# Squares of the residual stream taken once over all 512 columns, and summed in two groups

## What was changed

Each tile's square is now taken once, over all 512 columns, when its second half is there, and no squares are taken in the first half. The squares use four buffers in turn (tile t and tile t+4 share one). TensorE sums them in two groups of four tiles over 512 columns: the first after tile 4 of the second half, the second after the first step of the fourth unit. `h_total` and `h_spread` stand one step later in that unit (after steps 2 and 5 instead of 1 and 4). ScalarE waits for the first group before the square of tile 4.

```diff
--- before.py
+++ after.py
@@ -382,7 +382,7 @@
 
         def squares_of(t):
 
-            return sq[:, t // 2, half(t % 2)] if t < 4 else work[:, t // 2 - 2, half(t % 2)]
+            return sq[:, t % 4, :] if t % 4 < 2 else work[:, t % 4 - 2, :]
 
         def side_of(hd):
 
@@ -399,7 +399,6 @@
 
         x_rows = [x[0, c * P:(c + 1) * P, :] for c in range(CH)]
         OPEN_X = {(0, 0): (0, 2), (0, 1): (0, 3), (0, 3): (1, 0), (0, 4): (1, 1), (0, 5): (1, 2), (0, 6): (1, 3)}
-        OPEN_SQUARES = {(0, 5): (0, 0), (1, 1): (0, 1), (1, 5): (1, 0), (1, 7): (1, 1)}
 
         block = ctx.enter_context(nc.Block())
 
@@ -447,7 +446,7 @@
                             other_rows()
                         if j == 7:
 
-                            sp.wait_ge(stat_h, 4 * L["b_in"] + 4)
+                            sp.wait_ge(stat_h, 2 * L["b_in"] + 2)
                             sp.dma_start(ws_raw[:, :, :], gm_w_s[z].rearrange("g t s -> t g s")).then_inc(ws_in, 16)
                             sp.wait_ge(a_lo_done, 2 * DT * (L["b_in"] + 1))
                             sp.dma_start(bs[:, :, :], gm_b_s[z].partition_broadcast(P)).then_inc(bs_in, 16)
@@ -541,8 +540,8 @@
                         if hf == 0 and k == 1:
                             products(0, 0, [ENTRY - 1])
                             products(0, 1, [ENTRY - 1])
-                        if k % 4 == 3:
-                            square_sums(b, hf, k // 4)
+                        if hf == 1 and k == 4:
+                            square_sums(b, 0)
                         if hf == 0 and b and k == 3:
                             f_sums(b, 1)
                         if hf == 0 and b and k == 6:
@@ -555,9 +554,11 @@
                 for k in range(DT):
                     last = product(acc[:, bank, :], w_hi[:, slot, k, :], w_lo[:, slot, k, :], a_hi[:, k, :], a_lo[:, k, :],
                                    k == 0, k == DT - 1)
-                    if k == 1:
+                    if k == 0:
+                        square_sums(b, 1)
+                    if k == 2:
                         h_total(b)
-                    if k == 4:
+                    if k == 5:
                         h_spread(b)
                 last.then_inc(unit_done, 1)
 
@@ -584,10 +585,8 @@
                             last = piece_of(c, k, w_hi, a_lo, False, k == DT - 1)
                             if k == DT - 1:
                                 last.then_inc(v_mm, 1)
-                        if b and k % 4 == 3:
-                            square_sums(b, hf, k // 4)
-                        if not b and (hf, k) in OPEN_SQUARES:
-                            square_sums(0, *OPEN_SQUARES[hf, k])
+                        if hf == 1 and k == 4:
+                            square_sums(b, 0)
                         if not b and (hf, k) in OPEN_X:
                             x_transposes(*OPEN_X[hf, k])
                         if hf == 0 and b and k == 3:
@@ -628,11 +629,11 @@
                     spread = pe.transpose(st[:, 1, c * P:(c + 1) * P], r4[:, c:c + 1].broadcast_to([P, P]), ident[:, :])
                 spread.then_inc(r_spread, 1)
 
-            def square_sums(b, hf, grp):
-
-                pe.wait_ge(h_sq, step_of(b, hf, 4 * grp + 3))
+            def square_sums(b, grp):
+
+                pe.wait_ge(h_sq, DT * b + 4 * grp + 4)
                 for j in range(4):
-                    last = pe.matmul(st[32 * j:32 * j + 32, 0, half(hf)], ones[:, 0:32], squares_of(4 * grp + j), start=grp == 0, stop=grp == 1)
+                    last = pe.matmul(st[32 * j:32 * j + 32, 0, :], ones[:, 0:32], squares_of(j), start=grp == 0, stop=grp == 1)
                 last.then_inc(stat_h, 1)
 
             def f_sums(b, hf):
@@ -1207,9 +1208,9 @@
                         act.activation(a_hi[:, t, half(hf)], h[:, t, half(hf)], ACT.Copy,
                                        scale=gain[:, gain_of(b), t:t + 1]).then_inc(a_hi_done, 1)
                         if hf:
-
-                            act.wait_ge(stat_h, 4 * b + t // 4 + 1)
-                        act.activation(squares_of(t), h[:, t, half(hf)], ACT.Square).then_inc(h_sq, 1)
+                            if t == 4:
+                                act.wait_ge(stat_h, 2 * b + 1)
+                            act.activation(squares_of(t), h[:, t, :], ACT.Square).then_inc(h_sq, 1)
                         if hf == 0:
                             if b and t == 1 and G >= 2:
                                 split_unit(n0 + 2)
@@ -1223,7 +1224,7 @@
                                 root(1)
                 if not b:
                     act.activation(r4[:, 7:8], ones[:, 0:1], ACT.Sqrt)
-                act.wait_ge(stat_h, 4 * b + 4)
+                act.wait_ge(stat_h, 2 * b + 2)
                 act.activation(work[:, 2, :], st[:, 0, :], ACT.Copy).then_inc(h_part, 1)
                 split_unit(n0 + AHEAD + 1)
                 act.wait_ge(stat_rd, 3 * b + 1)
@@ -1241,10 +1242,10 @@
                             act.activation(a_hi[:, t, half(hf)], h[:, t, half(hf)], ACT.Copy, scale=gain[:, gain_of(0), t:t + 1]).then_inc(a_hi_done, 1)
                         if hf == 0 and pair < AHEAD:
                             split_unit(pair + 1)
-                        for t in (2 * pair, 2 * pair + 1):
-                            if hf:
-                                act.wait_ge(stat_h, t // 4 + 1)
-                            act.activation(squares_of(t), h[:, t, half(hf)], ACT.Square).then_inc(h_sq, 1)
+                        for t in (2 * pair, 2 * pair + 1) if hf else ():
+                            if t == 4:
+                                act.wait_ge(stat_h, 1)
+                            act.activation(squares_of(t), h[:, t, :], ACT.Square).then_inc(h_sq, 1)
 
             def gain_of(b):
```

## The program it belongs to

```python
def rms_norm(x, g):
    x32 = x.astype(jnp.float32)
    y = x32 * lax.rsqrt(jnp.mean(x32 * x32, axis=-1, keepdims=True) + RMS_EPS)
    return (y * g.astype(jnp.float32)).astype(x.dtype)

def reference(x, positions, norm_g, ...):
    h = x
    for i in range(DEPTH):                      # 4 layers
        kind, j = i % N_MIXERS, i // N_MIXERS   # gMLP, attention, retention, gMLP
        a = rms_norm(h, norm_g[i, 0])
        m = ...                                 # the token mixer of this layer on a
        h = h + rms_norm(m, norm_g[i, 1])
        f = swiglu_ffn(rms_norm(h, norm_g[i, 2]), ffn_w_gate[i], ffn_w_up[i], ffn_w_down[i])
        h = h + rms_norm(f, norm_g[i, 3])
    return h
```

## The kernel as it stood

| | |
|---|---|
| median of 3 runs | 2884.64 us (2883.46 to 2887.12) |
| profiled execution, its time | 2888.68 us |
| its span | 2886.7 us |
| granted TensorE clock, mean | 0.995 |
| TensorE matmul busy | 2841.5 us (98%) |
| VectorE busy | 1355.0 us (47%) |
| ScalarE busy | 978.3 us (34%) |
| GpSimd busy | 589.1 us (20%) |
| TensorE's waits for the gelu (gvt) at the gMLP entries | 1.4 us, 2 times |
| ScalarE's waits for the sums of squares (L635) before L1227 | 27.1 us, 8 times |

### Profiler output for the unedited kernel

The page is one execution under the profiler, slowest core; times in us unless marked ns, Lnnn a source line. Parts: engine busy times, 40 slices in busy tenths (PEclk is TensorE's granted clock), DMA queues, the critical chain, the costliest instruction groups (busy, mean ns, idle before and its releaser), DMA issues. The chain is left out here.

```text
span 2886.7 us, 37777 instructions
## 1 busy us (share of the span) xinstructions
PE 2841.5 (98%) x14556; PEld 2346.6 (81%) x14556; DVE 1355.0 (47%) x1691; ACT 978.3 (34%) x1564; POOL 589.1 (20%) x496
## 2 busy tenths in 40 slices
PE   8999999999999999999999999999999999999998
PEld 6888888888876688888877787888888888888887
DVE  4464443345667654333445556443334365443332
ACT  4332433225254443232422323332323333332222
POOL 0021322203201232220212122222212012222212
PEclk9999999999999999999999999999999999999999
DMA  4323233334510023333332322233332333233331
GB/s 161 90 81 95 76 106 94 98 96 128 137 42 1 8 73 109 99 92 100 97 89 74 87 73 73 74 102 102 91 101 79 117 88 88 74 104 93 99 94 61
DMA packets 460069, 256.07 MB, mean 89 GB/s; under 512 B 9664, under 2 KB 447792, under 8 KB 459824
## 3 DMA queue, kind: packets, MB, share of 16 engines
q1 hardware_dynamic: 457792, 249.65, 29.8%
q10 hardware_dynamic: 1872, 3.74, 0.4%
q0 software_dynamic: 288, 1.05, 0.1%
HBM read 248.11 MB, written 2.10 MB: 87 GB/s over the span
## 5 line engine op out<-in xcount | busy, mean ns | idle before, releaser
L1522 DVE TENSOR_TENSOR w_lo<-w_raw,w_hi 128x1024 fp32r<-128x1024 f32 x461 | 630.4, 1369 | 869.0 <-ACT w_hi L1125 868.4
L513 PE MATMUL acc<-a_hi,w_hi 128*128 128x512 f32 x2264 | 889.4, 393 | 1.9 <-DVE work L1921 1.4
L515 PE MATMUL acc<-a_hi,w_lo 128*128 128x512 f32 x2264 | 879.5, 388 | 0.0
L514 PE MATMUL acc<-a_lo,w_hi 128*128 128x512 f32 x2072 | 807.0, 389 | 0.0
L1125 ACT ACTIVATE w_hi<-w_raw 128x1024 fp32r<-128x1024 f32 x461 | 483.6, 1050 | 510.0 <-PE acc L515 504.0
L513 PEld LDWEIGHTS acc<-a_hi,w_hi 128*128 128x128 f32 x2264 | 425.8, 188 | 93.2 <-issue 7.4
L515 PEld LDWEIGHTS acc<-a_hi,w_lo 128*128 128x128 f32 x2264 | 425.4, 188 | 88.2
L514 PEld LDWEIGHTS acc<-a_lo,w_hi 128*128 128x128 f32 x2072 | 389.7, 188 | 79.9 <-issue 1.4
L515 PE MATMUL acc<-hid_hi,w_lo 128*128 128x512 f32 (+1 forms) x704 | 264.5, 376 | 0.0
L514 PE MATMUL acc<-hid_lo,w_hi 128*128 128x512 f32 (+1 forms) x704 | 264.5, 376 | 0.0
L513 PE MATMUL acc<-hid_hi,w_hi 128*128 128x512 f32 (+1 forms) x704 | 264.5, 376 | 0.0
(11 more groups left out here) (312 smaller groups left out, 3453.2 us busy)
## 6 DMA issues: line engine op xcount, KB each, us to landing
w_raw<-ffn_w_gate SPq DMA_DIRECT2D x88, 512.0 KB, 3.8
w_raw<-ffn_w_up SPq DMA_DIRECT2D x88, 512.0 KB, 3.8
w_raw<-gm_w_in SPq DMA_DIRECT2D x64, 512.0 KB, 4.1
w_raw<-ffn_w_down SPq DMA_DIRECT2D x64, 512.0 KB, 3.8
w_raw<-ret_w_in SPq DMA_DIRECT2D x48, 512.0 KB, 3.8
w_raw<-gm_w_out SPq DMA_DIRECT2D x32, 512.0 KB, 3.8
w_raw<-ffn_w_down SPq DMA_DIRECT2D x32, 384.0 KB, 3.3
w_raw<-nsa_w_in SPq DMA_DIRECT2D x21, 512.0 KB, 4.1
```

What stands on the lines that cost most here:

```text
L513: pe.matmul(o_bank, lhs_hi, rhs_hi, start=start, stop=False)
L514: pe.matmul(o_bank, lhs_hi, rhs_lo, start=False, stop=False)
L515: return pe.matmul(o_bank, lhs_lo, rhs_hi, start=False, stop=stop)
L1522: dve.tensor_tensor(w_lo[:, slot, :, :], w_raw[:, slot, :, :], w_hi[:, slot, :, :].bitcast(f32), ALU.subtract).then_inc(lo_done, 1)
```

## Forecast, written ahead of the run

TensorE, busy for 98% of the span, was taken to bound the kernel. Costs of 10 + 2.6 less savings of 4 and 2.5 gave about +6 us: 2890.9 us, between 2885 and 2896 (faster 0.13, same 0.37, slower 0.5).

## Measured

Change in run time: +0.62%.

The changed kernel takes 2902.7 us (median; 2901.3 to 2905.6) against 2884.9 us: 17.8 us more, a ratio of 1.0062 with a 95% interval of 1.0046 to 1.0078. It takes longer, as forecast, but by three times as much.

The account below looks back on a forecast made before the run.

Parts of the forecast that it names:

- The stall: Second half: a_hi of tiles 5 to 7 waits behind square 4's buffer; 1.2 us each, some 10 us in eight boundaries.
- Four microseconds saved on the sums: TensorE's sums: two wide groups of about 1.08 us replace four of 0.66 us, saving 0.5 us per boundary.
- 2.5 us of other waits given back: First half: ScalarE loses eight squares, weight splits come earlier; 2.5 us back from TensorE's 4.6 us a_hi wait and small waits.
- The late spread: Spread one step (0.69 us) later delays first bank's release: 0.2 us in six boundaries, 0.7 us in two, together 2.6 us.

## Looking back

### Why the prediction was right in direction and too small in size

The change was forecast to cost about 6 us; it cost 17.8 us. The main cause was named: the square of tile 4 goes into the buffer of the square of tile 0, so ScalarE waits for TensorE's first group of sums, which now comes only after tile 4 of the second half; a_hi of tiles 5 to 7 (the rounded input of the next block's matmuls) stands behind that wait in ScalarE's order, and TensorE, which bounds the kernel, runs dry for 1.15 us in each of seven boundaries. With only the order on ScalarE changed (all a_hi first, then the squares that wait) the kernel took 2891.8 us instead of 2902.7 us. That shows some 10 of the 17.8 us to be this wait. Most of the rest is the late spread of 1/rms: with it alone put one step earlier the kernel took 2896.5 us.

Point by point:

- **The stall, forecast at 1.2 us and 10 us in all: right.** Measured 1.15 us in each of seven boundaries and 0.78 us at the opening, and 10 to 11 us with what hangs on it (the fourth unit went on another 0.27 us late, behind a late split on VectorE).
- **Four microseconds saved on the sums: this step failed.** Four groups over 256 columns at 0.66 us were to become two over 512 columns at 1.08 us. The sizes were right: a wide group took 1.09 us. But the prediction counted all four narrow groups as time on the path. The second stood at the end of the first half, where TensorE then waits for the second half's a_hi, and that comes from a chain of its own (root, reciprocal, spread, scaling, addition). Without the group, the wait rose from 0.29 us to 0.85 us. When a useless group of the same shape was put back there (2905.0 us, not told apart from 2902.7 us), the wait fell to 0.29 us again and TensorE went on no later, within 0.01 us. So three narrow groups on the path (1.98 us) were replaced by two wide ones (2.18 us): by this estimate the sums cost 0.2 us a boundary and save nothing. The kernel with both edits (all a_hi first, the spread one step earlier) shows it too: it still has only the two wide groups, and took 2886.5 us, 1.0006 (0.9997 to 1.0015) of the time of the kernel before. With the two costs gone, the forecast's savings would have put it 6.5 us below the kernel before.
- **2.5 us of other waits given back: this step failed.** It was to come out of 4.6 us in which TensorE waited for a_hi, because squares leave ScalarE in the first half. TensorE's wait for the third unit there fell only from 0.95 us to 0.81 us, in three boundaries. The trace after names its end as VectorE's split into w_lo, which ended only 0.18 us earlier, though a_hi came 0.66 us earlier. The 4.6 us had been read as one wait, when it was two kinds at two places: these three, and six of 0.29 us at the start of the second half, which the change made longer.
- **The late spread, forecast at 2.6 us: too small.** With the spread alone put one step earlier the kernel took 2896.5 us, about 5.5 us less than the changed one. The prediction looked only at the release of the first PSUM bank and found 0.2 us for most boundaries. What comes after it in ScalarE's and VectorE's order is also late: table load, silu, and behind them the split of the sixth unit, for which TensorE waits 0.25 us in the boundary traced. That unit starts 8.02 us behind the spread before the change, and 8.01 us after it as well as with the spread put back: the path had no slack. Over the seven boundaries after the opening 0.37 to 1.09 us are paid, on average the whole step of 0.69 us, and not the part by which the first release is late.

So the sum was 10 + 2.6 - 4 - 2.5, and the runs give about 10 for the stall, 5.5 for the spread, and some 2 us that none of them resolves from zero for the rest (the estimate for the sums is of that size). Both terms that were subtracted were not there.

The Trainium skill, Perfetto Trace Analysis, section Optimization Strategy, says that the same gap coming back on the engine that should be saturated can mean too little SBUF or PSUM for the next tile. The trace agrees: 1.15 us seven times, from four buffers for eight squares; here a new order cured it without a fifth buffer. The same page of the Trainium skill, section Optimizing Scalar/DVE Operations, says that larger operations can raise throughput if the engine is saturated. ScalarE was busy for 34% of the span before, and no saving from its 8.6 us less of work is to be seen.

### What to carry to other kernels

When an operation is moved later, look at what stands behind it in its engine's order: a wait for a buffer held up the later instructions of that engine here, also those on which the bounding engine depended, and here putting the urgent ones first gave back some 10 us. Work taken from the bounding engine counts only if that engine does not wait next, so go to each place of the removal and read what ends the wait behind it before adding up the savings. A result that feeds a chain over several engines (here the scale) should be priced at the full step by which it comes late, unless every consumer in the chain is seen to have slack.

### What the runs showed of the hardware that was not expected

The spans of the two profiled executions differ by 12.8 us, the medians by 17.8 us. Part of this is TensorE's clock, which fell in the profiled execution before and not in the one after, at the same place (the end of attention). Windows there, before and then after: stretch, its length, busy us of the engines, then granted clock, DMA share and GB/s.

```profile
992.00:996.00 4.00, 3.94 (x22) 3.13 (x23) 0.70 (x2) 0.60 (x1) 0.04 (x1) 0.50 0.03 6
```

```profile
996.00:1000.00 4.00, 4.00 (x32) 3.21 (x31) 0.69 (x1) 0.97 (x2) 1.29 (x1) 1.00 0.01 2
```

A granted clock of 0.50 is the lower level, 1.2 GHz, and 1.00 is 2.4 GHz. TensorE had waited 1.89 us and 1.56 us just before in the one execution and 1.88 us and 1.56 us in the other, so nearly equal waits were followed by either level. The matmuls there took 0.63 us instead of 0.39 us, and the execution before lost 2.4 us against the one after. It lost 1.0 us more near 1780 us, where both executions were at the lower level and the one before stayed there longer. A single pair of profiles can therefore be some microseconds off on this kernel; the shift of matching matmuls over one boundary is the safer reading.
